# The order of 64 experts in a mixture-of-experts layer: rank times 25, modulo 64, in place of largest and smallest in turn

## The chip, the cores and the metric

The kernel runs on one core of one Trainium2 chip. The metric is the device time of one execution in microseconds (us). Three runs of the kernel before gave 2266.16 us in the median (2257.2 to 2276.79). One execution was also recorded by the profiler.

## What is computed

One layer of a streaming encoder on 1088 tokens (1024 of a prompt, 64 of a later chunk) with 1024 channels. The first half (modulated norm, gated convolution, windowed attention, merge, output projection) is not touched. The second half is a shared SwiGLU expert and 64 routed ones:

```
h = rms_norm(x) * (1 + sc2) + sh2
scores = sigmoid(h @ w_router)                # 64 experts in 8 groups
top_idx, top_w = 8 experts of the best 4 groups, weights normalised, times 2.5
ffn = swiglu(h, shared) + sum over the 8 experts e of a token:
        top_w * (silu(h @ w_gate[e]) * (h @ w_up[e])) @ w_down[e]
x = x + g2 * ffn ;  y = rms_norm(x) * final_gain
```

Each expert has two matrices of 1024x256 and one of 256x1024, in float32: 3 MB. A token picks 8 experts, so there are 8704 pairs of token and expert. The order in which the experts are worked is free, since their results are added.

With the reference's inputs, 6 experts get over 256 tokens, 21 get 129 to 256, and 37 get at most 128.

## The kernel before, in words

**Stages.** A front part, attention, branches and mixing, and a stage that also routes, take the first half of the time. Then the experts run (`experts`), then a tail that adds the shared expert and the residual, normalises and stores.

**Blocks.** Each expert's tokens are cut into blocks of 128. In units of blocks, the 6 experts have 3, the 21 have 2 and the 37 have 1: 6x3 + 21x2 + 37 = 97 blocks, and one empty block makes the number even. The kernel works this out on the chip. `size` is 64 times the number of blocks less the expert's number, and `rnk` is how many experts have a greater size: rank 0 has the most blocks, and among equals the lowest number comes first. The count of tokens inside a block plays no part.

**Order.** `ordc` gives each expert its place. Before, it is the smaller of 2 times the rank and 127 less 2 times the rank: place 0 has rank 0, place 1 rank 63, place 2 rank 1, place 3 rank 62. The small experts with one block lie at all odd places, and from place 53 on also at the even ones, since only 27 experts have more than one block. In blocks per expert the sequence is

```
places  0..11: 3 1 3 1 3 1 3 1 3 1 3 1
places 12..52: 2 1 2 1 ... 2 1 2         (21 twos, 20 ones)
places 53..63: 1 1 1 1 1 1 1 1 1 1 1
```

TensorE turns `ordc` into the list `ord_e` (the expert at each place) and into the first block of each expert. Tables by block (`blk_ord`, `blk_split`) tell the engines when an expert begins. All loops read these tables; no instruction of the expert stage depends on the order by its place in the program.

**One block.** GpSimd (POOL) gathers 128 rows of `h_rows` (1024 channels and 64 router weights) by an indirect DMA into one of two buffers `ex_rows`; TensorE transposes them (`ex_pt`), ScalarE (ACT) and VectorE (DVE) copy them out as a rounded high part and a low part; TensorE multiplies by gate and up in three passes of high and low parts (`ex_pgu`, 24 matmuls), then the hidden values are formed, transposed (`ex_ph`) and multiplied by the down matrix (`ex_py`, 12 matmuls). ACT copies the result to `ex_y` and POOL adds it into `sum_rows` in memory by an indirect DMA. A scatter waits until the one before it has landed, and the gather after it is queued behind it on POOL.

**Weights.** SyncE (SP) loads each expert's matrices into staging tiles `ex_stage_gu` and `ex_stage_dn`, two slots each. ACT rounds them (`ex_wgu_hi`, `ex_wdn_hi`) and DVE takes the rest (`ex_wgu_lo`, `ex_wdn_lo`), two slots each again. The split of an expert is done while the expert before it is worked, once per expert, and the load of the expert two places on begins when its staging slot has been split. So a queue of about two experts stands between memory and TensorE; an expert with 2 or 3 blocks lets it fill, one with 1 block drains it.

Of the kernel before, what the change touches and what calls it, by code (L numbers as in the profile page):

```python
# [25 lines left out]
I32 = mybir.dt.int32  # L26
ALU = mybir.AluOpType
# [16 lines left out]
NE, TOPK, NG, GS, TOPG = 64, 8, 8, 8, 4  # L44
# [15 lines left out]
KEY0 = 32768.0  # L60
NOWHERE = float(1 << 20)
SH1, SC1, G1, SH2, SC2, G2 = range(6)


C_ID = 0
# [57 lines left out]
class Program:  # L123
# [32 lines left out]
    def sb(self, name, shape, dt=F32):  # L156
        cm = self.nc.sbuf_tensor(name, shape, dt)
        t = cm.__enter__()
        self.live[name] = cm
        return t  # L160
# [1075 lines left out]
    def mix_and_route(self):  # L1236
# [30 lines left out]
        with ExitStack() as st:  # L1267
            sb = lambda n, s, d=F32: st.enter_context(nc.sbuf_tensor(n, s, d))
# [51 lines left out]
            size = sb("rt_size", [NE, 1])  # L1320
            bcol, above = after_mix(NE)[0:NE], after_mix(NE)[0:NE]
            rnk = sb("rt_place", [NE, 1])
            back = sb("rt_back", [NE, 1])
            ordc = sb("ordc", [NE, 1])
            lessh = sb("lessh", [NE, NE], BF16)
            nbi = sb("rt_nbi", [1, 1], I32)
# [25 lines left out]
            with nc.Block() as block:  # L1352
# [207 lines left out]
                def _(dve):  # L1560
                    link = self.link_of(dve, "dve")
# [96 lines left out]
                    dve.wait_ge(size_rows, 1)  # L1658
                    link(dve.tensor_scalar(above[:, :], prow[:, :], size[:, 0:1], None, ALU.is_gt))
                    link(dve.tensor_reduce(rnk[:, :], above[:, :], AX.X, ALU.add))  # L1660
                    link(dve.tensor_scalar(back[:, :], rnk[:, :], -2.0, float(2 * NE - 1), ALU.mult, ALU.add))
                    link(dve.scalar_tensor_tensor(ordc[:, :], rnk[:, :], 2.0, back[:, :], ALU.mult, ALU.min))
                    dve.tensor_copy(bcol[:, :], ordc[:, 0:1].to_broadcast([NE, NE])).then_inc(order_ready, 1)
                    dve.tensor_scalar(ohw[:, :], con[0:NE, C_IB:C_IB + NE], ordc[:, 0:1], None, ALU.is_equal).then_inc(order_ready, 1)
                    dve.wait_ge(order_rows, 1)
# [577 lines left out]
```

## Time and profile before

| what | before |
|---|---|
| median of 3 runs | 2266.16 us |
| profiled execution | 2262.28 us, span 2260.5 us |
| PE busy | 2148.8 us (95%) |
| DVE, ACT, POOL busy | 54%, 44%, 22% |
| mean DMA rate over the span | 171 GB/s |
| expert blocks | first `ex_ph` 1249.66 us, last 2199.31 us |

The span is the time between the first and the last instruction in the record; 1.8 us of the execution lie around it. The expert loop is measured here by the starts of `ex_ph` (line 1990), one pair of transposes per block: the distance between two of them is the time of a block.

### The profile page before, as it was taken

Reading aid. Unit: us, or ns where it says so; the run is one execution under the profiler, and the core shown is the slowest. Engines: PE = TensorE matmul, PEld = TensorE weight load, DVE = VectorE, ACT = ScalarE, POOL = GpSimd, SP = SyncE. Lnnn points to the kernel's source line nnn. Section 1 sums busy time; section 2 is a strip of 40 time slices with the busy share of each in tenths; the row PEclk is TensorE's granted clock in tenths of the full one; section 3 lists DMA queues with packets and bytes.
Section 4 is the critical chain, followed back from the end, with each engine's and each line's share of the span. In section 5 each row is a group of like instructions: output and inputs, shape, how many; then the busy total and the mean of one; then the engine's idle time right before and its main releaser. Section 6 shows DMA issues by size and latency. Waiting matters only on the chain. (4 is left out here: it accounts for less than half of the span.)

```text
span 2260.5 us, 41094 instructions
## 1 busy us (share of the span) xinstructions
PE 2148.8 (95%) x11442; PEld 1831.2 (81%) x11443; DVE 1225.1 (54%) x2118; ACT 986.7 (44%) x1759; POOL 502.2 (22%) x541
## 2 busy tenths in 40 slices
PE   5999899999999989999988999999999999999888
PEld 2767559999999989997866888888887788888773
DVE  4623782112232332126677666677777677777865
ACT  3403892111111021103411566676766667667652
POOL 1300000000000000000001243435444354444555
PEclk9999999999999999999998999999999999999999
DMA  7360201112111001135321878899888899889976
GB/s 292 130 233 9 97 10 47 46 46 66 47 40 43 28 29 46 43 116 181 119 92 61 293 243 275 240 292 302 284 288 285 285 296 302 284 283 299 323 227 217
DMA packets 147803, 386.66 MB, mean 171 GB/s; under 512 B 21836, under 2 KB 86292, under 8 KB 123172
## 3 DMA queue, kind: packets, MB, share of 16 engines
q1 hardware_dynamic: 117764, 307.15, 37.3%
q0 software_dynamic: 29808, 78.05, 14.8%
q8 instruction: 31, 0.51, 0.1%
q10 hardware_dynamic: 176, 0.75, 0.1%
q14 instruction: 24, 0.20, 0.0%
HBM read 349.48 MB, written 70.07 MB: 186 GB/s over the span
## 5 line engine op out<-in xcount | busy, mean ns | idle before, releaser
L1911 POOL COPY ex_index_gather<-place_x 128x1 int32 (+1 forms) x101 | 104.4, 1034 | 996.9 <-issue 996.9
L2134 DVE TENSOR_TENSOR ex_wgu_lo<-ex_stage_gu,ex_wgu_hi (+1 forms) x256 | 297.1, 1222 | 50.8 <-ACT ex_wgu_hi L2060 50.8
L1983 PE MATMUL ex_pgu<-ex_wgu_hi,ex_xT_hi 128*128 (+1 forms) x784 | 315.0, 402 | 10.0 <-DVE ex_xT_lo L2146 10.0
L1983 PE MATMUL ex_pgu<-ex_wgu_hi,ex_xT_lo 128*128 (+1 forms) x784 | 308.6, 394 | 0.0
L1983 PE MATMUL ex_pgu<-ex_wgu_lo,ex_xT_hi 128*128 (+1 forms) x784 | 307.8, 393 | 0.0
L2060 ACT CAST ex_wgu_hi<-ex_stage_gu (+1 forms) x256 | 249.5, 1047 | 49.7 <-DMA ex_stage_gu<-in_w_exp_up 24.5
L1900 POOL DMA_INDIRECT sum_rows<-ex_y,ex_index_scatter x98 | 171.5, 1750 | 401.8 <-issue 329.6
L978 PE MATMUL cv_ph<-fourth_r,cv_split 128*128 128x352 f32 (+1 forms) x1152 | 222.8, 328 | 2.1 <-DVE cv_split L1024 2.1
L978 PEld LDWEIGHTS cv_ph<-fourth_r,cv_split 128*128 128x128 f32 x1152 | 196.8, 189 | 2.2 <-DVE cv_split L1024 2.2
L1983 PEld LDWEIGHTS ex_pgu<-ex_wgu_hi,ex_xT_hi 128*128 128x128 f32 x784 | 148.9, 190 | 41.4 <-issue 11.8
L1983 PEld LDWEIGHTS ex_pgu<-ex_wgu_hi,ex_xT_lo 128*128 128x128 f32 x784 | 147.8, 189 | 31.5
L1983 PEld LDWEIGHTS ex_pgu<-ex_wgu_lo,ex_xT_hi 128*128 128x128 f32 x784 | 148.1, 189 | 28.8
L2140 DVE TENSOR_TENSOR ex_wdn_lo<-ex_stage_dn,ex_wdn_hi (+1 forms) x128 | 151.3, 1224 | 35.9 <-ACT ex_wdn_hi L2065 33.0
L2002 PE MATMUL ex_py<-ex_wdn_hi,ex_hT_hi 128*128 x392 | 162.3, 414 | 8.5 <-DVE ex_hT_lo L2159 8.3
L2002 PE MATMUL ex_py<-ex_wdn_hi,ex_hT_lo 128*128 x392 | 154.9, 395 | 0.0
L1893 POOL DMA_INDIRECT ex_rows<-h_rows,ex_index_gather x100 | 122.8, 1228 | 140.6 <-issue 123.3
L2002 PE MATMUL ex_py<-ex_wdn_lo,ex_hT_hi 128*128 x392 | 153.9, 392 | 0.0
L470 PE MATMUL qk_pp<-wqkv_r,fourth_r 128*128 128x512 f32 (+1 forms) x432 | 138.1, 401 | 4.6 <-DVE wqkv_r L561 4.3
L2076 ACT COPY ex_y<-ex_py 128x512 f32<-128x512 f32 x196 | 107.3, 582 | 68.0 <-PE ex_py L2002 42.6
L2065 ACT CAST ex_wdn_hi<-ex_stage_dn (+1 forms) x128 | 128.4, 1056 | 7.1 <-issue 6.5
L2146 DVE TENSOR_TENSOR ex_xT_lo<-ex_pt,ex_xT_hi 128x512 fp32r<-128x512 f32 x196 | 125.8, 683 | 9.7 <-ACT ex_xT_hi L2070 9.7
L1908 POOL COPY place_w<-ex_rows (+1 forms) x99 | 131.0, 1323 | 0.0
(333 smaller groups left out, 4016.1 us busy)
## 6 DMA issues: line engine op xcount, KB each, us to landing
ex_stage_gu<-in_w_exp_gate SPq DMA_DIRECT2D x64, 1024.0 KB
ex_stage_gu<-in_w_exp_up SPq DMA_DIRECT2D x64, 1024.0 KB, 10.4
ex_stage_dn<-in_w_exp_down SPq DMA_DIRECT2D x64, 1024.0 KB, 7.6
front_room<-in_w_ada SPq DMA_DIRECT2D x26, 512.0 KB, 5.6
w_ahead<-in_w_in SPq DMA_DIRECT2D x24, 512.0 KB, 3.8
third<-in_w_ada SPq DMA_DIRECT2D x16, 512.0 KB, 8.8
early_late<-in_w_in SPq DMA_DIRECT2D x16, 512.0 KB, 3.8
front_room<-in_w_in SPq DMA_DIRECT2D x3, 2048.0 KB, 12.4
```

What stands on the lines that cost most here:

```text
L470: last = pe.matmul(pp[u % 2][:R, :], h_parts[px][:, k, t * P:t * P + R], w[pw][:, k, :], start=(k == 0 and (pw, px) == PASSES[0]), stop=(k ...
L978: last = pe.matmul(ph[jj % 2][:, c, 0:b - a], wp[jj % 3][pw][:, k, :], h[px][:, k, a:b], start=(k == 0 and (pw, px) == PASSES[0]), stop=(k ...
L1893: pool.indirect_dma_start(xr[o][:, :], None, self.h2_rows, bass.IndirectOffsetOnAxis(ap=ixx[o][:, 0:1], axis=0), bounds_check=TOK - 1, oob ...
L1900: pool.indirect_dma_start(self.sum_rows, bass.IndirectOffsetOnAxis(ap=ixy[o][:, 0:1], axis=0), y[o][:, :, :].rearrange("p a n -> p (a n)") ...
L1908: pool.tensor_copy(place_w[:, bass.ds(b, 1)], xr[o][:, bass.ds(e + D, 1)]).then_inc(weights, 1)
L1983: last = pe.matmul(pgu[:, :], xT[a][:, k, :], w, start=(k == 0 and (a, c) == PASSES[0]), stop=(k == KT - 1 and (a, c) == PASSES[-1]))
L2002: last = pe.matmul(py[j][:, :], hT[a][:, f, :], w, start=(f == 0 and (a, c) == PASSES[0]), stop=(f == NF - 1 and (a, c) == PASSES[-1]))
L2060: act.copy(gu_piece(0, slot, q), gu_raw(slot, q)).then_inc(gu_hi, 1)
L2065: act.copy(dn_piece(0, slot, j), dn_raw(slot, j)).then_inc(dn_hi, 1)
L2134: dve.tensor_tensor(gu_piece(1, slot, q), gu_raw(slot, q), gu_piece(0, slot, q).bitcast(F32), ALU.subtract).then_inc(gu_lo, 1)
L2140: dve.tensor_tensor(dn_piece(1, slot, j), dn_raw(slot, j), dn_piece(0, slot, j).bitcast(F32), ALU.subtract).then_inc(dn_lo, 1)
L2146: dve.tensor_tensor(xT[1][:, 4 * r:4 * r + 4, :], pt[r][:, :, :], xT[0][:, 4 * r:4 * r + 4, :].bitcast(F32), ALU.subtract).then_inc(x_lo, 1)
```

## The change

Rank r is placed at 25r modulo 64. Since 25 is odd, each place is taken once. The product is written as an integer, masked with 63, and converted back.

```diff
+SPREAD = 25
...
-            back = sb("rt_back", [NE, 1])
+            back = sb("rt_back", [NE, 1], I32)
...
-                    link(dve.tensor_scalar(back[:, :], rnk[:, :], -2.0, float(2 * NE - 1), ALU.mult, ALU.add))
-                    link(dve.scalar_tensor_tensor(ordc[:, :], rnk[:, :], 2.0, back[:, :], ALU.mult, ALU.min))
+                    link(dve.tensor_scalar(back[:, :], rnk[:, :], float(SPREAD), None, ALU.mult))
+                    link(dve.tensor_single_scalar(back[:, :], back[:, :], NE - 1, ALU.bitwise_and))
+                    link(dve.tensor_copy(ordc[:, :], back[:, :]))
```

The new sequence of blocks per expert, place 0 to 63:

```
3 1 2 1 1 2 1 1 2 1 2 3 1 2 1 1 2 1 1 2 1 1 2 1 2 3 1 2 1 1 2 1
1 2 1 1 3 1 2 1 1 2 1 1 2 1 1 2 1 2 3 1 2 1 1 2 1 1 2 1 1 3 1 2
```

There are 14 places where two experts with one block follow each other, and none where three do.

The first place in the program is VectorE in the routing stage, where the place of each expert is formed (`rt_place` is the rank, `rt_back` the helper, `ordc` the place, `fourth` scratch). Before:

```order
L1660 TENSOR_REDUCE rt_place<-fourth 64x1
L1661 TENSOR_SCALAR rt_back<-rt_place 64x1
L1662 SCALAR_TENSOR_TENSOR ordc<-rt_place,rt_back 64x1
L1663 COPY fourth<-ordc 64x64
L1664 TENSOR_SCALAR ohw<-con,ordc 64x64
```

With the change, where all lines stand one or two lower in the file:

```order
L1661 TENSOR_REDUCE rt_place<-fourth 64x1
L1662 TENSOR_SCALAR rt_back<-rt_place 64x1
L1663 TENSOR_SCALAR rt_back<-rt_back 64x1
L1664 CAST ordc<-rt_back 64x1
L1665 COPY fourth<-ordc 64x64
L1666 TENSOR_SCALAR ohw<-con,ordc 64x64
```

One small instruction has been added. The second place is SP's queue in the expert stage, the loop that loads an expert's three matrices:

```order
L1799 TENSOR_LOAD ord_e
L1799 ISA x2
L1834 ISA x2
L1831 ISA
L1831 DMA ex_stage_gu<-in_w_exp_gate 128x2048
L1831 ISA
L1831 DMA ex_stage_gu<-in_w_exp_up 128x2048
L1834 ISA
L1831 ISA
L1831 DMA ex_stage_dn<-in_w_exp_down 128x2048
```

It has the same rows after the change, two lines lower in the file. What moves is which expert `ord_e` names, and thus how many blocks lie between two loads.

## Rows read from the trace of the kernel before

**Rows 1.** Page, part 1: busy time of each engine.
```profile
PE 2148.8 (95%) x11442; PEld 1831.2 (81%) x11443; DVE 1225.1 (54%) x2118; ACT 986.7 (44%) x1759; POOL 502.2 (22%) x541
```

**Rows 2.** Page, part 5: costliest groups, count, busy us, mean ns, idle before.
```profile
L2134 DVE TENSOR_TENSOR ex_wgu_lo<-ex_stage_gu,ex_wgu_hi (+1 forms) x256 | 297.1, 1222 | 50.8 <-ACT ex_wgu_hi L2060 50.8
L1983 PE MATMUL ex_pgu<-ex_wgu_hi,ex_xT_hi 128*128 (+1 forms) x784 | 315.0, 402 | 10.0 <-DVE ex_xT_lo L2146 10.0
```

**Rows 3.** Timeline of PE, block starts: start us, us, instruction, idle before.
```profile
1249.66 0.50 PE L1990 MATMUL ex_ph<-con,ex_s 128*128 128x128 f32 x2 [0.56 <-DVE ex_s L2155]
...
1476.08 0.39 PE L1990 MATMUL ex_ph<-con,ex_s 128*128 128x128 f32 x2
...
2032.37 0.39 PE L1990 MATMUL ex_ph<-con,ex_s 128*128 128x128 f32 x2
2041.75 0.39 PE L1990 MATMUL ex_ph<-con,ex_s 128*128 128x128 f32 x2
...
2079.27 0.39 PE L1990 MATMUL ex_ph<-con,ex_s 128*128 128x128 f32 x2
2090.06 0.39 PE L1990 MATMUL ex_ph<-con,ex_s 128*128 128x128 f32 x2
...
2110.32 0.49 PE L1990 MATMUL ex_ph<-con,ex_s 128*128 128x128 f32 x2
...
2168.52 0.50 PE L1990 MATMUL ex_ph<-con,ex_s 128*128 128x128 f32 x2
...
2199.31 0.39 PE L1990 MATMUL ex_ph<-con,ex_s 128*128 128x128 f32 x2
```

**Rows 4.** Busy time by stretch of the expert stage, clock, DMA share, GB/s.
```profile
1249.70:1476.10 226.40, 225.56 (x1105) 189.73 (x1106) 148.41 (x198) 140.54 (x220) 88.64 (x118) 1.00 0.81 257
1476.10:2079.30 603.20, 589.97 (x2854) 491.29 (x2853) 438.69 (x556) 411.42 (x619) 274.28 (x306) 0.99 0.90 292
2110.30:2168.50 58.20, 50.12 (x231) 39.82 (x230) 47.09 (x56) 41.35 (x60) 31.00 (x25) 1.00 0.93 324
1249.70:2199.30 949.60, 922.46 (x4454) 767.35 (x4455) 677.87 (x863) 632.42 (x957) 424.16 (x479) 1.00 0.88 283
```

**Rows 5.** The same view, three parts of the middle stretch.
```profile
1485.00:1693.90 208.90, 207.73 (x1016) 173.93 (x1015) 156.45 (x199) 146.94 (x221) 98.78 (x106) 1.00 0.91 292
1693.90:1847.60 153.70, 145.22 (x691) 119.14 (x690) 107.07 (x136) 99.71 (x151) 68.56 (x76) 0.99 0.90 290
1847.60:1999.90 152.30, 151.16 (x737) 126.27 (x736) 115.56 (x146) 106.81 (x161) 69.25 (x80) 1.00 0.92 294
```

**Rows 6.** Waits of PE, 1476 to 2079 us: total, times, longest.
```profile
PE ex_pt L1972 <- DMA ex_rows<-h_rows,ex_index_gather: 9.0, 12, 2.4
PE ex_pgu L1983 <- DVE ex_xT_lo L2146: 3.0, 4, 1.0
```

**Rows 7.** Waits of ACT, 2110 to 2170 us.
```profile
ACT ex_wgu_hi L2060 <- DMA ex_stage_gu<-in_w_exp_up: 16.8, 5, 3.6
```

**Rows 8.** Issues of DMA by stretch, count and median us to landing: 1250 to 1476.
```profile
ex_stage_gu<-in_w_exp_gate SPq DMA_DIRECT2D x13, 1024.0 KB
...
sum_rows<-ex_y,ex_index_scatter POOLq DMA_INDIRECT x23, 8.3
```

**Rows 9.** The same view, 1476 to 2079.
```profile
ex_stage_gu<-in_w_exp_gate SPq DMA_DIRECT2D x42, 1024.0 KB
...
sum_rows<-ex_y,ex_index_scatter POOLq DMA_INDIRECT x61, 8.6
```

**Rows 10.** Timeline of DVE, the line that is changed and its neighbour.
```profile
1170.04 0.15 DVE L1661 TENSOR_SCALAR rt_back<-rt_place 64x1 f32<-64x1 f32 x1
1170.22 0.15 DVE L1662 SCALAR_TENSOR_TENSOR ordc<-rt_place,rt_back 64x1 f32<-64x1 f32 x1
```

**Rows 11.** Chain that ended last, 2195 to 2223 us: start us, us, what.
```profile
2207.83 6.06 DMA sum_rows<-ex_y,ex_index_scatter
2214.88 3.69 DMA sum_rows<-ex_y,ex_index_scatter
```

**Rows 12.** Timeline of PE in the tail: its first wait after the expert loop's end.
```profile
2226.37 1.95 PE L2018 MATMUL ex_pt<-cb_room,shared 128*128 128x512 f32 x4 [1.18 <-DVE cb_room L2215]
```

## The prediction

> **What bounds the kernel now.** I began with the busy times: PE is busy for 95% of the span, no other engine for more than 54% [rows 1]. So the question is how much idle time the change can add to or take from PE, and where. The costliest groups give the two counts that matter [rows 2]: 784 matmuls of one kind at 8 per block are 98 blocks, and 256 splits at 4 per expert are 64 experts. Work per block is PE's; work per expert is a load of 3 MB and a split. The change alters neither count. It alters only how the experts' loads lie between the blocks.
>
> The second view is the timeline of PE, by block. Where PE is not held up, a block takes 2041.75 − 2032.37 = 9.38 us [rows 3]. From the first block start to the last there are 97 intervals in 2199.31 − 1249.66 = 949.65 us; at 9.38 us they would take 909.9. So **39.8 us is all that waiting costs in the expert loop**, with what the clock loses after a wait. The row "1.00" for the granted clock says full speed, 2.4 GHz, nearly everywhere [rows 4].
>
> Split by the three patterns of the old order, with block starts from rows 3:
>
> - 3 1 3 1 (12 experts, 24 blocks): 226.42 us against 225.1: excess 1.3, nearly all of it in the first block.
> - 2 1 2 1 ... 2 (41 experts, 62 blocks): 603.19 us against 581.6: excess 21.6, or 0.35 per block.
> - 1 1 1 ... (11 experts, 11 blocks): 120.04 us against 103.2: excess 16.9.
>
> What ends last differs. In the run of singles ACT waits for the weights to land, 16.8 us in five blocks [rows 7], while DMA moves 324 GB/s at a share of 0.93 [rows 4]; five blocks take 2168.52 − 2110.32 = 58.2 us, 11.64 each [rows 3]. There the load of an expert is the bound. In the middle stretch the weights are in time, and PE waits for gathered rows, 9.0 us in 12 waits [rows 6]; a scatter takes 8.6 us to land in the median [rows 9] against 8.3 in the first stretch [rows 8], and the next gather is queued behind the next scatter, which waits for that landing. With a block of 9.38 us there is little slack. The first stretch moved 257 GB/s, the middle 292 [rows 4]; the gate loads issued were 13 for 24 blocks and 42 for 62 [rows 8, 9]. So the early part has DMA time to spare, which the two-expert queue cannot store, and the end has too little.
>
> **The change, part by part.**
>
> *The run of 11 singles goes.* Its excess of 16.9 us goes, but these experts go elsewhere: the whole loop now has 64 experts on 97 blocks, 1.52 blocks per expert. The middle stretch has 62/41 = 1.51. By density the new loop is the old middle stretch from end to end.
>
> *The 3 1 3 1 stretch goes too.* Its 24 blocks waited for almost nothing; spread out they sit at the density at which the middle loses 0.35 us per block.
>
> *The middle's price for all.* 97 × 0.35 = 33.8 us, and 1.3 for the start as before: 35.1 against 39.8, **−4.7 us**.
>
> *A second sum, by patterns, as a check.* The new order has 14 pairs of neighbouring singles. The trace has one pair behind a 2 and ahead of trouble: places 53 and 54. PE needs 10.79 us for the first (2079.27 to 2090.06) [rows 3] and 9.38 for the second, 1.41 us over. Fourteen of these are 19.7 us. The other 97 − 28 = 69 blocks stand at 2s, 3s and lone singles; the quiet parts of the middle stretch cost (208.9 − 22 × 9.38) = 2.5 us in 22 blocks and (152.3 − 16 × 9.38) = 2.2 in 16 [rows 5], 0.13 per block: 9.0 us. With the start 1.3, together 30.0 us: −9.8. The two sums bound each other; I take the first, since it has a loud part in it too (1693.9 to 1847.6: 153.7 us for 15 blocks, excess 13.0 [rows 5]), and the gathers' lateness is not tied to a pattern I can name. The unknown is the excess per block at even density. Its nearest rows are 0.13 (quiet parts) and 13.0/15 = 0.87 (loud part); 97 blocks at these ends are 13 and 84 us, which with the start gives 14 and 86. The lower end is a real possibility; the upper would need the loud part to hold for 900 us, and it did not hold for 160.
>
> *DMA demand.* 283 GB/s over the 949.6 us [rows 4] is 269 MB. In 909.9 us it would be 295 GB/s, and the run of singles reached 324. So even spacing fits under what DMA has shown, with 9% to spare; before, the first stretch ran at 257 and the end asked for more than it got. That makes the loop feasible at PE's pace on average, not in each moment. The Trainium skill (HBM Reference, Specifications) gives about 358 GB/s as a core's effective share of its memory. By that rule pairs of singles would never find the memory short, and of the 39.8 us only the 1.3 at the start would be left, a time near 2228; the trace's 324 GB/s with its DMA engines 93% busy [rows 4] speaks against it.
>
> *The end.* The last real expert now has 2 blocks (130 tokens, so the second holds 2 rows), before 1 block of 121. Its scatter took 6.06 us; one with almost nothing to add took 3.69 [rows 11]: 2.4 us sooner. But PE is busy with the tail's own sums until then and waits only 1.18 us [rows 12], so no more than **−1.2 us** comes of it. The loads for the tail also start about a block earlier; that is hidden behind the same PE work.
>
> *Routing.* One more small DVE instruction, of some 0.15 us and spaced at 0.18 [rows 10], in a chain for which TensorE waits: **+0.2 us**. The conversion to an integer and back is of the same size, 64 values. SP's and POOL's instructions are the same in number. No wait is added.
>
> *Sum:* −4.7 − 1.2 + 0.2 = −5.7 us. The profiled 2262.28 would become 2256.6; it lies 3.9 us under the median, so from the median 2266.16 the forecast is **2260 us**. A change of 1% is 22.7 us, about what a measurement of this kernel can tell from none; the forecast is no change by that bound.
>
> **The rivals.**
>
> *A: the two-expert queue smooths it all.* With never more than two singles in a row, the queue of two slots absorbs every dip, and the rows come in time: 0.13 us per block as in the quiet parts, excess 14: −26, and −1 from the rest, **2239 us**. For it: the average demand fits under 324, and places 54 and 53 together cost only 1.41. Against it: the middle stretch has the same density with better local spacing (2 1 2 1 rather than 1 1 2) and still lost 21.6.
>
> *A2: no shortage at all,* the mechanism of the memory figure: only the start's 1.3 is left, −38.5 − 1.0: **2227 us**. Against it: the middle stretch had row waits at 292 GB/s, well under any such ceiling [rows 4, 6].
>
> *B: each pair of singles is a short tail.* In 1 1 2 three experts' loads fall on four blocks, 37.5 us; three at the singles' pace of 11.64 take 34.9, and the 2 adds rows. If the loads are not ahead when a pair comes, the 28 singles in pairs take 11.64 instead of 9.38: 63.3 us, with 9.0 for the others and 1.3: 73.6, +33.8 − 1.0: **2299 us**. It decides from the point where a pair begins with an empty queue, that is where the block before it did not buy back the deficit: 2.26 × 2 = 4.5 us per pair against 18.76 − 11.64 = 7.1 us bought back by each 2. For it: two thirds of the order is now 1 1 2, and DMA also carries the rows of the 2. Against it: the 7.1 exceeds the 4.5, and places 53 and 54 did not behave so.
>
> *C: nothing moves,* because the places come out as before or the waiting is independent of order: 2266 us. The tables are computed afresh and the arithmetic is exact in these small numbers, so this is slight.
>
> **How the numbers follow.** Chances: forecast 0.59 (its own range 0.2 to 0.6 us of excess per block, 21 to 60 us, so 2246 to 2285), A 0.20, A2 0.05, B 0.13, C 0.03. Faster by over 1% is under 2243.5: most of A and all of A2, 0.21. Slower by over 1% is over 2288.8: most of B, and a half-strength B does not reach it, 0.11. The rest, 0.68, is within 1%. For 8 in 10 I take 2236 to 2284: this holds most of A, the forecast and C, and leaves out A2, B and the forecast's rim.
>
> **What the new profile would show.** If the step on the singles is right, intervals of 11.6 us in a row are gone and the wait of ACT for `in_w_exp_up` falls from 16.8 us to a few. If the step on density is right, the DMA rate is near 290 GB/s in every part of the loop, and waits for gathered rows appear in the first 226 us, where there were none; their sum over the loop is 15 us or more. Under A PE's waits sum to under 5 us; under B, ACT's waits for weights are spread over the pairs and exceed 40 us. The distance from first to last `ex_ph` should be 945 us. I would be wrong if the lateness of gathers in the middle came from the full 2-block experts sitting side by side there, and not from density: then spreading them cures it, and A holds.

## The result: slower by 1.2%, outside the range

The changed kernel took 2296.21 us in the median of four runs (2289.71 to 2304.04), the kernel before 2268.21 (2257.2 to 2276.79). The ratio is 1.0121, with a 95% interval of 1.0093 to 1.0148. I had forecast 2260 us and no change, with a range of 2236 to 2284. The rival that ended near the measured time is B, at 2299 us, to which I had given 0.13, though the wait it named is not the one that grew.

The profiled execution took 2289.71 us, with a span of 2287.9. First the block starts on PE (start us, us, instruction, idle before), which answer to [rows 3]:

```profile
1251.83 0.50 PE L1992 MATMUL ex_ph<-con,ex_s 128*128 128x128 f32 x2 [0.55 <-DVE ex_s L2157]
...
2228.50 0.39 PE L1992 MATMUL ex_ph<-con,ex_s 128*128 128x128 f32 x2
```

The loop takes 976.67 us where it took 949.65. Against 97 × 9.38 = 909.9 us, the time lost is now 66.8 us; it was 39.8. That difference, 27.0 us, is 1.2% of the time. Outside the loop the two profiles nearly agree: the first block starts 2.2 us later and the tail is 1.8 us shorter. So the result lies in the expert loop. From here on "excess" is this number (66.8 here), for each kernel from its own first and last block start. It comes from one profiled execution per kernel, which lay up to 9 us from that kernel's median, so differences of a few us in it mean little.

Then the waits of PE in the changed loop (total us, times, longest), which answer to [rows 6]:

```profile
PE ex_pt L1974 <- DMA ex_rows<-h_rows,ex_index_gather: 30.0, 27, 2.9
PE ex_pgu L1985 <- DVE ex_xT_lo L2148: 8.4, 11, 1.1
PE ex_ph L1992 <- DVE ex_s L2157: 5.7, 8, 0.9
```

Gathered rows come late 27 times for 30.0 us. In the middle stretch before it was 12 times for 9.0 us, and over the whole loop before it was 10.1 us in 13 waits. The waits listed sum to 44.3 us of the 66.8; a lower clock after a wait is a part of the rest (below). ACT's waits in the same loop:

```profile
ACT ex_y L2078 <- DMA sum_rows<-ex_y,ex_index_scatter: 77.7, 35, 4.5
...
ACT ex_wgu_hi L2062 <- DMA ex_stage_gu<-in_w_exp_up: 5.7, 11, 2.1
```

The wait for weights, which held the run of singles before [rows 7], is down to 5.7 us in the whole loop, from 24.5. What grew is the wait for a scatter to land before `ex_y` may be overwritten: 77.7 us. In the loop before, it was 16.8:

```profile
ACT ex_y L2076 <- DMA sum_rows<-ex_y,ex_index_scatter: 16.8, 10, 4.2
```

The stretch around a pair shows how it happens. The chain that ended last runs from 1931 to 2005 us through one scatter after another (start us, us, what), each from its issue to its landing, with about 1 us of small steps of POOL between two:

```profile
1931.93 10.38 DMA sum_rows<-ex_y,ex_index_scatter
...
1943.34 10.22 DMA sum_rows<-ex_y,ex_index_scatter
...
1954.59 10.49 DMA sum_rows<-ex_y,ex_index_scatter
...
1966.11 11.27 DMA sum_rows<-ex_y,ex_index_scatter
...
1978.41 6.39 DMA sum_rows<-ex_y,ex_index_scatter
...
1985.82 10.38 DMA sum_rows<-ex_y,ex_index_scatter
...
1997.24 6.99 DMA sum_rows<-ex_y,ex_index_scatter
```

From one issue to the next there are 11.41, 11.25, 11.52, 12.30, 7.41 and 11.42 us, 10.9 in the mean, each about 1 us more than the landing. PE wants a block every 9.38 us. The gather for a later block stands on POOL behind each scatter, so it is issued later and later, and PE's timeline in the same stretch shows the bill:

```profile
1978.70 1.16 PE L1974 MATMUL ex_pt<-con,ex_rows 128*128 128x128 f32 x8 [0.29 <-DMA ex_rows<-h_rows,ex_index_gather]
...
1983.60 0.50 PE L1992 MATMUL ex_ph<-con,ex_s 128*128 128x128 f32 x2 [0.91 <-DVE ex_s L2157]
...
1993.35 1.31 PE L1974 MATMUL ex_pt<-con,ex_rows 128*128 128x128 f32 x8 [2.87 <-DMA ex_rows<-h_rows,ex_index_gather]
1998.70 0.39 PE L1992 MATMUL ex_ph<-con,ex_s 128*128 128x128 f32 x2
```

The block that begins at 1983.60 takes 15.10 us. Part of that is the clock: right after the wait of 2.87 us six matmuls of `ex_py` take 0.63 us each, where the others take 0.39, and the granted clock over the block is 0.89.

This isn't a matter of the pairs alone. I followed every scatter of the loop from its issue to its landing, by the semaphore events of the trace. In the changed kernel 91 of 96 scatters were followed by the next within 1.6 us of their landing; in the kernel before it was 90 of 95. So in both orders the scatters form an almost unbroken chain, and each result has lain ready in `ex_y` for a while before its scatter is issued: 6.9 us in the mean before, 7.8 after. From issue to issue the chain's mean step is 9.85 us before (a landing of 8.8 in the mean and 1.1 behind it) and 10.08 after (9.0 and 1.1). Both are longer than PE's 9.38, and both are close to the mean time of a block, 949.65/97 = 9.79 and 976.67/97 = 10.07 us. Over the loop as a whole the pace is that of the scatters in either order; the change made their step 0.2 us longer.

Sorted by the place at which they are seen, the 66.8 us are: 38.1 in the 28 singles of the 14 pairs, 17.9 in the 2s and 3s right behind a pair, and 10.8 in all 22 other experts, the first block's start with them. So 56 of 66.8 us lie at pairs, 4.0 us per pair.

The rate by stretch, which answers to [rows 4]:

```profile
1251.80:1475.00 223.20, 217.77 (x1055) 181.00 (x1055) 159.62 (x205) 148.46 (x226) 99.07 (x110) 1.00 0.86 282
1475.00:2079.00 604.00, 575.23 (x2744) 474.58 (x2742) 428.97 (x540) 399.12 (x602) 277.11 (x299) 0.99 0.87 283
2079.00:2228.50 149.50, 139.28 (x659) 114.02 (x658) 90.54 (x120) 84.13 (x133) 63.79 (x76) 0.99 0.79 236
1251.80:2228.50 976.70, 932.28 (x4454) 769.60 (x4455) 679.13 (x863) 631.70 (x958) 439.96 (x483) 0.99 0.85 276
```

DMA is asked more evenly (282 GB/s in the first part, 257 before), and yet the middle moves less than before, 283 against 292, and the whole loop 276 against 283. The bytes to move are the same, so the lower rate only follows from the longer loop.

### The profile page after: what moved, and what is told of

It reads as the page before. It is cut to its first block and busy times, and to the rows that moved or that the text cites. A ratio compares the mean times of both kernels' runs of the same rounds, so it can differ in the third digit from the quotient of the medians.

```text
span 2287.9 us, 41095 instructions
## 1 busy us (share of the span) xinstructions
PE 2161.8 (94%) x11442; PEld 1833.4 (80%) x11443; DVE 1226.9 (54%) x2119; ACT 985.7 (43%) x1759; POOL 518.6 (23%) x541
## 5 line engine op out<-in xcount | busy, mean ns | idle before, releaser
L1913 POOL COPY ex_index_gather<-place_x 128x1 int32 (+1 forms) x101 | 115.7, 1146 | 995.7 <-issue 995.7
L1910 POOL COPY place_w<-ex_rows (+1 forms) x99 | 158.1, 1597 | 0.0
L2078 ACT COPY ex_y<-ex_py 128x512 f32<-128x512 f32 x196 | 106.8, 587 | 110.7 <-DMA sum_rows<-ex_y,ex_index_scatter 77.7
L1974 PEld LDWEIGHTS ex_pt<-con,ex_rows 128*128 128x128 f32 x784 | 100.9, 193 | 60.8 <-issue 45.2
L1974 PE MATMUL ex_pt<-con,ex_rows 128*128 128x128 f32 x784 | 108.8, 283 | 41.1 <-DMA ex_rows<-h_rows,ex_index_gather 40.6
L1913 POOL COPY ex_index_scatter<-place_x 128x1 int32 (+1 forms) x98 | 146.8, 1498 | 0.0
```

Source lines behind the costliest of these rows:

```text
L1910: pool.tensor_copy(place_w[:, bass.ds(b, 1)], xr[o][:, bass.ds(e + D, 1)]).then_inc(weights, 1)
L1913: pool.tensor_copy(t[:, :], place_x[:, bass.ds(b, 1)]).then_inc(idx, 1)
L1974: last = pe.transpose(pt[r][:, k, :], xr_k[o][:, 4 * r + k, :], self.ident)
L2078: act.copy(y[o][:, j, :], py[j][:, :]).then_inc(y_ready, 1)
```

## The experiments

Orders other than the two given are written with a table in place of the arithmetic of the kernel before. From the rank to the place DVE then takes 0.99 us, where it took 0.57 with the old formula. The edit, here with the digits of the order that puts the pairs behind the 3s (`con` has the table as 64 more columns):

```diff
+PLACES = '3113113113113113112121212121212121212121212121212121212121211111'
...
-                    link(dve.tensor_scalar(back[:, :], rnk[:, :], -2.0, float(2 * NE - 1), ALU.mult, ALU.add))
-                    link(dve.scalar_tensor_tensor(ordc[:, :], rnk[:, :], 2.0, back[:, :], ALU.mult, ALU.min))
+                    link(dve.tensor_scalar(above[:, :], con[0:NE, C_IB:C_IB + NE], rnk[:, 0:1], None, ALU.is_equal))
+                    link(dve.tensor_tensor(above[:, :], above[:, :], con[0:NE, C_PLACE:C_PLACE + NE], ALU.mult))
+                    link(dve.tensor_reduce(ordc[:, :], above[:, :], AX.X, ALU.add))
```

All ratios are to the kernel before, measured beside the run on the same chip. There are three such groups on three chips, in which the kernel before had a median of 2265.1 us (half loads and quarter splits in the changed order, the order without pairs, the order with pairs behind 3s in front), 2267.66 (the two sums with one array left out, half loads in the old order, 2s in pairs) and 2269.4 (the rest). Times from different groups are therefore compared by their ratios.

**1. Is it the weight loads? Half loads, changed order.**

```diff
+                        dst, src = dst[:, 0:part], src[:, 0:part]
...
-                            load(p, e, i % 2)
+                            load(p, e, i % 2, PIECE // 2)
...
-                        load(2, e, i % 2)
+                        load(2, e, i % 2, PIECE // 2)
```

> The changed kernel with half of each expert's weights loaded inside the loop (the other half of a staging slot keeps what it held, so the experts' results are not the reference's). DVE, ACT, PE and POOL do the same work; rows are gathered and scattered as before. Theory M (weight loads crowd the 16 DMA engines in a pair, scatters and gathers land late, and the chain of scatters falls behind): waits for gathered rows go almost entirely, excess under 15 us instead of 66.8, time about 2240 us or less. Rival V (DVE's and ACT's splits in neighbouring blocks hold up POOL's copies or ACT's copy of y): the load size does not matter, excess stays above 50, about 2290 us.

Measured: 2241.41 us, ratio 0.9901 (0.9861 to 0.994), excess 13.0. The landing of a scatter (least, median, most) in the changed kernel, where the profile lists it, was

```profile
DMA to landing us min/median/max: 6.0/9.4/11.8
```

and with half loads

```profile
DMA to landing us min/median/max: 4.4/7.5/10.5
```

The profile lists it for one of the two buffers of `ex_y` only, and not for the same one in the two kernels. Followed for both buffers over the whole loop, the median falls from 9.4 to 8.1 us and the mean from 9.0 to 7.9. With the 1 us behind it the chain now fits into 9.38 us: only 68 of 96 scatters are followed by the next within 1.6 us of their landing, and a result lies ready for 1.9 us in place of 7.8. PE waits for gathered rows no longer appear. 54 us of the 66.8 go in the profiles, and 2.2% of the time, about 50 us, by the ratios. Theory M holds.

**2. Is it the splits? A quarter of DVE's work, changed order.**

```diff
-                                split_gu(later, later % 2)
+                                split_gu(later, later % 2, DE // 4)
...
-                                split_dn(following, following % 2)
+                                split_dn(following, following % 2, 128)
```

> The changed kernel with DVE's low parts of the weights formed for a quarter of the columns inside the loop (the rest keeps old values, so the experts' results are not the reference's). Loads and ACT's rounding are whole. Rival V (DVE's splits hold up POOL and the chain): POOL's small copies fall from 1.5 us to 0.7, excess falls to 25 us or less, 2255 us or less. Theory M (DMA crowding): excess stays at 50 us or more, 2280 us or more, though slots come free earlier.

Measured: 2281.64 us, ratio 1.0076 (1.0055 to 1.0098), excess 57.1. POOL's copies (count, busy us, mean ns) in the changed kernel:

```profile
L1910 POOL COPY place_w<-ex_rows x93 | 153.9, 1655 | 0.0
L1913 POOL COPY ex_index_scatter<-place_x 128x1 int32 x93 | 143.5, 1543 | 0.0
```

and with quarter splits:

```profile
L1910 POOL COPY place_w<-ex_rows (+1 forms) x95 | 77.3, 813 | 0.0
L1913 POOL COPY ex_index_scatter<-place_x 128x1 int32 x94 | 76.7, 816 | 0.0
```

The copies halve, as rival V said, but the excess falls only by 9.7 us. So the splits do hold up POOL's copies, and that is a small share of the cost: theory M's 50 us or more and 2280 us or more hold, rival V's 25 and 2255 do not. The Trainium skill (SBUF — State Buffer, section "SBUF: two separate sides") says that a VectorE instruction with two SBUF inputs and a GpSimd instruction that reads SBUF shut each other out for its whole length; the halved copies agree with it.

**3. Is the chain of scatters the link? Two arrays of sums, changed order.**

```diff
-                        wait(y_stored[1 - o], landed_before)
                         wait(y_ready, value)
-                        pool.indirect_dma_start(self.sum_rows, bass.IndirectOffsetOnAxis(ap=ixy[o][:, 0:1], axis=0),
+                        pool.tensor_copy(ixy[o][:, :], place_x[:, bass.ds(b, 1)]).then_inc(idy, 1)
+                        wait(idy, count)
+                        pool.indirect_dma_start((self.sum_rows, self.odd_rows)[o], bass.IndirectOffsetOnAxis(ap=ixy[o][:, 0:1], axis=0),
```

> The changed order with the chain between scatters cut: even blocks add into one array of sums, odd blocks into a second, so that a scatter waits only for the one two blocks before it, and the copy of its index moves in front of it. The second array is left out of the output, so this isn't the whole sum; the tail is as before. Theory C (the landing of each scatter before the next, made longer by crowding, is the link through which a pair of singles delays the gathers): waits for rows shrink from 40.6 us to under 10, the excess from 66.8 to 25 or less, time 2260 us or less. Rival G (the gathers themselves land late under crowding, chain or no chain): excess stays above 50, 2280 us or more.

Measured: 2250.3 us, ratio 0.9926 (0.9901 to 0.9951), excess 19.6 (in an execution of 2242.71 us, 7.6 under the median; by the ratios the gain on the changed kernel is 1.9% or 44 us). The 40.6 us of the expectation include one wait of 10.6 us before the first block; in the loop it was 30.0. Loads, splits, gathers and bytes are those of the changed kernel; the waits of PE in the loop are now

```profile
PE ex_pgu L1985 <- issue: 8.7, 11, 2.1
PE ex_pgu L1985 <- DVE ex_xT_lo L2148: 2.6, 3, 1.2
PE ex_py L2004 <- DVE ex_hT_lo L2161: 1.0, 1, 1.0
PE ex_pgu L1985 <- DVE ex_wgu_lo L2136: 0.8, 1, 0.8
PE ex_ph L1992 <- DVE ex_s L2157: 0.6, 1, 0.6
```

No wait for rows is among them. Theory C holds and G falls: crowding alone does not delay the gathers enough, it does so through the scatter before them. The edit also takes one of POOL's three copies out of the way of the next gather; since halving the copies was worth only 9.7 us, that can't explain the 47 us by which the excess fell. The loop moves 290 GB/s:

```profile
1252.00:2181.40 929.40, 916.10 (x4455) 767.11 (x4456) 675.89 (x863) 634.60 (x958) 395.10 (x483) 1.00 0.88 290
```

So what DMA can move was not the limit at the 276 GB/s of the changed loop.

**4. The same two cuts in the order of before.**

> The same cut in the order of before (the second array left out of the output). Theory C: the middle's 21.6 us of excess go, the tail of singles, held by weights landing, keeps its 16.9, so excess about 20 and 2245 us; then the changed order should be no worse than this one within 10 us. Rival G: excess stays near 40, 2265 us.

Measured: 2255.19 us, ratio 0.9944 (0.9925 to 0.9963), excess 30.4. Lone singles now cost nothing, and 19.2 of the 30.4 us are in the run of singles at the end, as expected from [rows 7]. The middle still has 6.6 us, and 4.5 stand at the 3s. So the size was missed: 2255 us lies midway between theory C's 2245 and rival G's 2265, and the excess is 30 where 20 was expected. The changed order is 5 us faster here by the medians, but the intervals of the two ratios overlap; what is clear is that it is no longer the slower one by 28 us.

> The order of before with half of each expert's weights loaded in the loop (results not the reference's, as with the changed order at half loads, which had 13.0 us of excess and 2241 us). Theory M (crowding by weight loads is the common cause): the two orders come out the same within 8 us, both near 2235 to 2245, since the 11 singles at the end no longer wait either. Rival (the order costs something else, such as splits in neighbouring blocks): this one is 20 us or more faster than the changed order at half loads, as at whole loads.

Measured: 2240.54 us, ratio 0.9874 (0.9845 to 0.9903), excess 14.9. At half loads the two orders are 0.3% apart by their ratios, about 6 us, with intervals that overlap, and 1.9 us in excess (13.0 and 14.9); at whole loads it was 28.0 us. So at half loads the order costs nothing that can be told from noise. With section 3, the cost of the changed order needs both: the traffic of the loads, and the chain.

**5. What in the order costs: pairs or evenness?** No pairs, 3s spread, the old end (`PLACES` = 3 1, then 2 1 four times, and so on to place 52, then eleven 1s):

> An order without pairs: 3 1 2 1 2 1 ... with the six 3s spread evenly over places 0 to 52, every second place a single, and the old tail of 11 singles kept. In the changed kernel 14 pairs of singles, each with the 2 or 3 behind it, hold some 56 of the 66.8 us of waiting, all other blocks about 10. Theory P (pairs cost, density doesn't): the excess stays near that of before, 35 to 45 us, so within 0.3% of the kernel before. Rival D (the excess is the price of density, and giving up the easy 3 1 3 1 front costs it): 86 blocks at 0.35 and the tail's 16.9 give 48 us and more, 2275 us or above.

Measured: 2270.51 us, ratio 1.003 (1.001 to 1.005), excess 39.9. The excess is that of before to 0.1 us, as theory P had it, and the tail is 0.5 us shorter; but the first block starts at 1257.20 us, where it was 1249.66 before. 4.9 of these 7.5 us arise before the rank is formed, in a part of the program that the order doesn't touch, and 2.6 between the rank and the first block. So what the median is up by, 5.4 us, is not seen in the expert loop. Without pairs, spreading the 3s and giving up the easy front stretch cost nothing there; the lone singles cost 14.8 us, 7.8 before, and the 2s and 3s that much less.

Pairs only behind 3s (3 1 1 six times, 2 1 twenty-one times, 1 1 1 1):

> An order that puts pairs of singles only behind 3s: 3 1 1 six times, then 2 1 twenty-one times, then 1 1 1 1. If a pair costs because loads of three experts fall on too few blocks (theory P), a 3 in front buys enough time: 3 1 1 has 1.67 blocks per expert against 1.5 of 2 1, the tail's 16.9 us shrink to about 5, and the time is 2255 us or less. If a pair costs its 2 to 4 us wherever it stands (rival, two splits and two loads in neighbouring blocks), six pairs cost 16 to 25 us and the time is 2265 to 2275 us.

Measured: 2259.39 us, ratio 0.9978 (0.9959 to 0.9997), excess 28.9: faster than the kernel before by a little, and 1.4% faster than the changed one (by the two ratios). The time lies between the two forecasts, 2255 or less and 2265 or more; the four singles at the end cost 2.3 us, where 5 were expected. Five pairs stand before another 3, one before a 2. In all, the 18 experts of the front cost 7.8 us: 1.4 at the start, and 6.4 for six pairs with what follows, 1.1 per pair. Behind a 2, in the changed order, 4.0 us are seen at each.

The 2s in pairs as well (2 2 1 1 ten times in the middle, front and end as before):

> The order of before with its middle 2 1 2 1 regrouped as 2 2 1 1 ten times; front, density and the end are as before. Theory P2 (a pair of singles pays because only two experts' weights and rows are ahead, however many blocks came before): ten pairs at 2.7 to 4.2 us each instead of twenty lone singles, +15 to +30 us, 2280 us or more. Rival B2 (what counts is blocks per expert over five or six places, here the same as before): within 8 us of the kernel before.

Measured: 2280.6 us, ratio 1.0056 (1.0033 to 1.0078), excess 60.2. It loses 13 us against before in the median (20 in the profiled execution, which was 9 us above the median), a little under P2's 15 to 30; B2, within 8, falls. Of the 37.7 us in the middle, 22.6 stand in the 11 2s that aren't right behind a pair, nearly all in the second 2 of 2 2 1 1, the third and fourth block behind the pair. Whether the pair of singles or the pair of 2s makes them isn't separated, since this order has both; my prediction named neighbouring 2s as the way in which I could be wrong. So where a wait is seen tells only roughly what caused it, and the 4.0 us per pair above is a sum over a repeating pattern, not the price of one pair anywhere.

The groups behind 3s, but spread evenly among the 2 1s:

> Pairs of singles only behind 3s as in 3 1 1 six times in a row, but those groups spread evenly among the 2 1s (3 1 1 2 1 2 1 2 1 ...), and 1 1 1 1 at the end. Measured: pairs behind a 3 in one front stretch 2259.4 us; the changed kernel, as even by blocks per expert but with 14 pairs behind 2s, 2296. Theory P (where a pair stands decides, evenness by itself costs nothing): within 6 us of 2259. Rival D (an easy front stretch, kept whole, is worth something, since even density makes the chain late everywhere): 2275 us or more.

Measured: 2275.57 us, ratio 1.0027 (1.0007 to 1.0047), excess 46.3. Rival D's 2275 us is reached by the plain number, but the kernel before was at 2269.4 on this chip, and at 2265.1 on the one that gave the 2259 us of the forecasts. By the ratios (1.0027 and 0.9978) this order is 0.5% or 11 us above the one with its groups in front: more than theory P's 6, less than D's 16, with 0.2% of doubt on either ratio. The same groups, only mixed, cost 17 us of excess more. The waits are not at the pairs (6.3 us in the six pairs and the singles at the end) but at the lone singles and 2s between them, 35.8 us. So theory P was too simple: where the 3s and their pairs are spread, the stretches between them become dearer. Without pairs the same spreading cost nothing in the loop, so the two don't simply add up. How much of the 28 us belongs to the pairs behind 2s and how much to the lost front stretch isn't shown; 11 us is what spreading cost where both could be compared.

**6. The chain cut, complete.** Three kernels with both arrays of sums, the second added to the first in the tail:

```diff
+                    def add_odd(t):
+                        pool.wait_ge(sum_loaded[t], 16)
+                        pool.dma_start(sums[t][:rows_of(t), :], self.odd_rows[t * P:t * P + rows_of(t), :],
+                                       accum_op=ALU.add).then_inc(odd_added[t], 16)
```

> The changed order with two arrays of sums as before, now complete: in the tail POOL adds the second array onto the first by nine accumulating DMAs. With the second array left out this order gave 2250.3 us. The added tail work is 4.5 MB more to move and nine issues of about 1 us on POOL, partly beside other work: +6 to +15 us. Theory C expects 2256 to 2265 us, faster than the changed kernel by 30 us or more. If the tail swallows it (POOL on the path twice per tile): 2275 us.

Measured, changed order: 2267.39 us, ratio 0.9995 (0.9977 to 1.0013), excess 22.5. It beats the changed kernel by 1.2% or 28 us (by ratios), where 30 us or more were expected, and lies 2 us above the upper end of 2265. The tail takes 74.5 us instead of 59.4.

> The same complete kernel with the order of before, which gave 2255.2 us with the second array left out. Theory C expects it level with or up to 10 us behind the changed order under two sums: 2258 to 2275. If the order by 25 costs by itself, this one is 20 us or more faster than it.

Measured, order of before: 2273.69 us, ratio 1.0027 (1.0007 to 1.0046), excess 27.5. Again a little behind the order by 25, by 6.3 us on the same chip, and within the 2258 to 2275 expected.

> The complete two-sums kernel with the order 3 1 1 six times, 2 1 twenty-one times, 1 1 1 1. That order took 28.9 us of waiting with the chain; without the chain it should be 12 to 20, 10 to 17 less, and the tail gives back 6 to 15: 2245 to 2262 us. Were the chain of no account for this order, it would be slower than 2259 by the tail, 2265 to 2275.

Measured, order with pairs behind 3s: 2262.11 us, ratio 0.9975 (0.9957 to 0.9994), excess 15.6, the smallest with whole loads. It ties with the same order with the chain kept (0.9978): in the profiles the loop gains 13 us and the tail loses 18 (78.4 us where it was 60.4), 12.1 of them in one wait of PE:

```profile
PE ex_pt L2034 <- DVE cb_room L2231: 12.1, 1, 12.1
```

Both are faster than the kernel before by 0.2%, at the edge of what can be told; the simpler one, a table of places and nothing else, is the one to keep.

## Why the prediction was wrong

**The step that failed is "The middle's price for all".** I took 0.35 us per block from the 2 1 2 1 stretch, because the new order has the same number of experts per block, and got 35.1 us. It was 66.8. Experts per block was the wrong measure. What it left out is the chain of scatters. I had set its 8.6 us of landing beside the block's 9.38 and called the difference "little slack"; with the 1.1 us from a landing to the next issue there was none, the mean step was 9.85 us. The loop already went at the pace of the chain, and in the changed order the step was 10.08. As far as the half loads show, that comes from the loads that lie beside the scatters, and two orders of equal density need not have the same of it. The sum by patterns had the same fault in one number: 1.41 us for a pair, from the only pair at the head of the tail. At places 53 and 54 a part of what that pair caused may lie in the blocks behind it, which I had booked to the run of singles; weights are late there too, so it can't be told apart. In the repeating pattern 4.0 us are seen per pair.

**What the range missed.** I had worked out 0.87 us per block as the upper end, 86 us of excess, and then wrote it off because the loud part of the middle "did not hold for 160" us. The loud part was the warning: 13 us in 15 blocks at the same density as its quiet neighbours showed that density doesn't fix the price. Without the 1.3 us at the start, 66.8 us is 0.68 per block. I stopped my own range at 0.6, and the interval at 2284.

**Rival B** gave 2299 us for a measured 2296, by another mechanism; that the number fits is luck. It said weights would be late; their waits fell to 5.7 us. Its test, "4.5 us per pair against 7.1 bought back", was of the weights' queue, and there it was right: that queue held. The queue I did not put in the balance was that of the scatters, though [rows 8, 9] and the sentence beside them named it.

**Right:** the run of 11 singles went, with its waits for weights. Waits for rows appear in the first 226 us (3.9 us by 1476 us). The tail is 1.8 us shorter, where I had −1.2.

**Not right, and small:** the distance from first to last block was 976.7 us, not 945, and the rate was 282, 283 and 236 GB/s in the three parts, not near 290 in each. The routing chain grew by 0.2 us as forecast, but from the rank to the first block it is 2.3 us more. 1.7 of them are in sixteen matmuls (`mx_pm<-mT,early_late`) that take 5.57 us where they took 3.88, at a granted clock of 0.68 in place of 1.00, after PE had waited 1.54 us for the chain in place of 1.36. The changed order with two sums doesn't show that loss, so what decides it is open.

**A**, an excess of 14, is what the kernel does when the loads are halved (13.0) or, nearly, when the chain is cut (19.6). In the second case the weights are whole, so the two-expert queue does smooth them in this order.

**Open:** why crowding lengthens the landing of a scatter, and how much of it is the reading or the writing of its rows, was not separated. Nor is it shown why pairs of singles lengthen the landing more than lone ones at equal density, or why the time before the first block differs by up to 9 us between the profiles.

## What to carry to other kernels

When an order is judged by its average load, look for a serial chain of transfers in the loop and compare its whole step with the engine's step, by means and not by medians: here 8.8 to 9.0 us of landing and 1.1 to the next issue, against 9.38. A quick test is to count how often the next issue follows a landing at once. Where it does so nearly always, what is put side by side counts, not the average; here the best order kept an easy stretch whole and put the pairs into it. A price per block from one pattern holds for that pattern only.

## What the runs showed that I had not expected

- Landing of a scatter of at most 128 rows of 4 KB in the changed order: 7.9 us in the mean with half loads and 9.0 with whole loads; DMA's share of busy time in the loop was 0.69 and 0.85. 1.1 us in landing went with 54 us of excess.
- With the chain cut, the same bytes at 290 GB/s left PE without one wait for rows, though a landing then took 9.6 us in the mean; with the chain, 276 GB/s and 27 such waits. Neither the rate nor the landing alone said which it would be.
- Accumulating the second array by nine DMAs lengthened the tail by 15 to 18 us in the three complete kernels; I had expected 6 to 15.
